# Rows of tokens through device memory in place of selection products, in a top-2-of-8 expert layer

## What was changed

The results of ranking give each token two row numbers, one for each of its experts. Two tables in device memory, `x_slots` and `y_slots`, have 128 rows for each expert and spare rows behind them. ScalarE's queue clears them during the Mamba-2 mixer. After the router, GpSimd's queue writes the token rows to `x_slots` by row number. Experts 1 to 7 load their 128 rows and TensorE transposes them (`turn_tokens`) in the place of the gather; expert 0 keeps the gather. Experts 0 to 6 store their results to `y_slots`; in the last expert GpSimd's queue gathers them by row number, four times 128 rows, and VectorE adds each with its weight (`take_back`). The last expert keeps the scatter. Some semaphores of the first layer are also joined into one, and the constants grow by five columns.

```diff
+BACK_AT = (8, 13, 18, 23)
...
+        rowf = sb("rowf", [TT, E])
+        rowm = sb("rowm", [TT, E])
+        slotf = sb("slotf", [TT, 2])
+        slot_of = sb("slot_of", [TT * 2], I32)
+        w_back = sb("w_back", [TT, 2])
+        x_slots = nc.dram_tensor("x_slots", (E * P + 2 * TT * P, D), F32).ap()
+        y_slots = nc.dram_tensor("y_slots", (E * P + 2 * TT * P, D), F32).ap()
...
+                if n == 2 and limit > 4:
+                    pool.wait_ge(sem("slots_cleared"), 32)
+                    pool.wait_ge(sem("slots_known"), 1)
+                    pool.wait_ge(sem("ln_done"), TT * 3)
+                    for t in range(TT):
+                        for c in range(2):
+                            pool.indirect_dma_start(x_slots[:, :], bass.IndirectOffsetOnAxis(slot_of[:, 2 * t + c:2 * t + c + 1], 0),
+                                                    x_tok[:, t, :], None).then_inc(sem("x_placed"), 16)
+                    pool.wait_ge(sem("oe_stored"), 32 * (E - 1))
+                    pool.wait_ge(sem("xg_made"), 2 * E + FIRST)
+                    for b in range(2 * TT):
+                        if b:
+                            pool.wait_ge(sem("rows_added"), b)
+                        pool.indirect_dma_start(xg_tok, None, y_slots[:, :], bass.IndirectOffsetOnAxis(slot_of[:, b:b + 1], 0)
+                                                ).then_inc(sem("rows_back"), 16)
...
+            act.wait_ge(sem("pool_set"), 2)
+            act.dma_start(x_slots[0:E * P, :].rearrange("(p r) (s c) -> p (r s) c", p=P, c=256),
+                          zerob[:, :].bitcast(F32).unsqueeze(1).to_broadcast([P, 4 * E, 256])).then_inc(sem("slots_cleared"), 16)
+            act.dma_start(y_slots[(E - 1) * P:, :].rearrange("(p r) (s c) -> p (r s) c", p=P, c=256),
+                          zerob[:, :].bitcast(F32).unsqueeze(1).to_broadcast([P, 4 * (1 + 2 * TT), 256])).then_inc(sem("slots_cleared"), 16)
...
+            def load_tokens(e, it):
+
+                act.dma_start(xg_tok, x_slots.rearrange("(e p) d -> e p d", p=P)[e]).then_inc(sem("xg_loaded"), 16)
...
+            y_rows = y_slots.rearrange("(e p) d -> e p d", p=P)
+
+            def output_copy(it):
+
+                act.wait_ge(piece_used, count(PPE, it, (CUT_E + stretch_end(True))))
+                act.wait_ge(sem("oe_stored"), count(32, it, 0))
+                for h in range(2):
+                    act.copy(oe[:, 512 * h:512 * h + 512], ps[:, 5 + h, :]).then_inc(sem("oe_hi_made"), 1)
+
+            def output_store(e, it, h):
+                act.wait_ge(sem("oe_hi_made"), count(2, it, h + 1))
+                cs = slice(512 * h, 512 * h + 512)
+                act.dma_start(y_rows[e][:, cs], oe[:, cs]).then_inc(sem("oe_stored"), 16)
...
+                        output_high(previous, stretch_end(True) - 1) if previous_e is None else output_copy(previous)
+                    if previous_e is not None and n in (START + 1, START + 2):
+                        output_store(previous_e, previous, n - START - 1)
...
+                    if n == HEAD_END and following_e is not None:
+                        load_tokens(following_e, it)
...
+            act.wait_ge(sem("x_placed"), 16 * 2 * TT)
             with act.Fori(0, E - 2, 2) as i:
-                expert_rest((i, 0), 0, (i, 1))
-                expert_head((i, 1), 1, (i, 0))
-                expert_rest((i, 1), 1, (i, 2))
-                expert_head((i, 2), 0, (i, 1))
-            expert_rest((0, E - 2), 0, (0, E - 1))
-            expert_head((0, E - 1), 1, (0, E - 2))
+                expert_rest((i, 0), 0, (i, 1), False, i + 1)
+                expert_head((i, 1), 1, (i, 0), i)
+                expert_rest((i, 1), 1, (i, 2), False, i + 2)
+                expert_head((i, 2), 0, (i, 1), i + 1)
+            expert_rest((0, E - 2), 0, (0, E - 1), False, E - 1)
+            expert_head((0, E - 1), 1, (0, E - 2), E - 2)
+            act.sem_inc(sem("G_copied"), E - 1)
+            act.wait_ge(sem("oe_stored"), 32 * (E - 1))
             expert_rest((0, E - 1), 1, None, True)
...
+            def take_back(b):
+
+                dve.wait_ge(sem("rows_back"), 16 * (b + 1))
+                t = b // 2
+                STT(yacc[:, t, :], xg_tok, w_back[:, t, b % 2:b % 2 + 1], yacc[:, t, :], ALU.mult, ALU.add
+                    ).then_inc(sem("rows_added"), 1)
+
+            def expert_head(it, odd, previous, previous_e, back=False):
                 for n in range(START, HEAD_END):
+                    if back and n - START in BACK_AT:
+                        take_back(BACK_AT.index(n - START))
...
+            link(STT(rowf[:, :, :], over_heads(iota8, TT), float(P), rank[:, :, :], ALU.mult, ALU.add))
+            link(TS(rowf[:, :, :], rowf[:, :, :], dump, None, ALU.subtract))
+            link(STT(rowf[:, :, :], rank[:, :, :], P - 0.5, rowf[:, :, :], ALU.is_lt, ALU.mult))
+            for c, oh in enumerate((oh1, oh2)):
+                link(TTO(rowm[:, :, :], rowf[:, :, :], oh[:, :, :], ALU.mult))
+                link(dve.tensor_reduce(slotf[:, :, c], rowm[:, :, :], AX, ALU.add))
+            link(STT(rowf[:, :, :], rank[:, :, :], P - 0.5, comb[:, :, :], ALU.is_lt, ALU.mult))
+            for c, oh in enumerate((oh1, oh2)):
+                link(TTO(rowm[:, :, :], rowf[:, :, :], oh[:, :, :], ALU.mult))
+                link(dve.tensor_reduce(w_back[:, :, c], rowm[:, :, 0:E - 1], AX, ALU.add))
+            link(STT(rowm[:, :, 0:2], slotf[:, :, :], 0.0, dump_of, ALU.is_equal, ALU.mult))
+            link(STT(slotf[:, :, :], slotf[:, :, :], dump, rowm[:, :, 0:2], ALU.add, ALU.add))
+            dve.tensor_copy(slot_of[:, :], slotf[:, :, :].rearrange("p t c -> p (t c)")).then_inc(sem("slots_known"), 1)
...
+                expert_rest((i, 0), 0, (i, 1), i, None, rank)
+                expert_head((i, 1), 1, None, None)
+                expert_rest((i, 1), 1, (i, 2), i + 1, None, rank)
+                expert_head((i, 2), 0, None, None)
+            expert_rest((0, E - 2), 0, (0, E - 1), E - 2, None, rank)
+            dve.sem_inc(sem("e_added"), 4 * (E - 1))
+            dve.sem_inc(sem("oe_lo_made"), 2 * (E - 1))
+            dve.sem_inc(sem("sel_rows_made"), E - 2)
+            select_rows(E - 1, (0, E - 1), rank)
+            expert_head((0, E - 1), 1, None, None, True)
...
+            def turn_tokens(it):
+
+                pe.wait_ge(sem("xg_loaded"), count(16, it, 0))
+                for q in range(2):
+                    for k in range(4):
+                        c = 4 * q + k
+                        last = pe.transpose(ps[:, 2 + q, k * P:(k + 1) * P], xg_tok[:, c * P:(c + 1) * P], ident)
+                    last.then_inc(sem("xg_made"), 1)
...
+                if j == 0 and main is None:
                     pe.wait_ge(sem("oe_lo_made"), count(2, it, FIRST))
+                elif j == 0 and main:
+                    pe.wait_ge(sem("oe_hi_made"), count(2, it, 0))
...
-                        gather(following)
+                        (turn_tokens if placed else gather)(following)
...
-                    if place(j - 1, 2) + 1 == PLACE_G:
+                    if place(j - 1, 2) + 1 == PLACE_G and not placed:
...
+            expert_head((0, 0), 0, None, 0)
             with pe.Fori(0, E - 2, 2) as i:
-                expert_rest((i, 0), 0, (i, 1))
-                expert_head((i, 1), 1, (i, 0))
-                expert_rest((i, 1), 1, (i, 2))
-                expert_head((i, 2), 0, (i, 1))
-            expert_rest((0, E - 2), 0, (0, E - 1))
-            expert_head((0, E - 1), 1, (0, E - 2))
+                expert_rest((i, 0), 0, (i, 1), False, True)
+                expert_head((i, 1), 1, None, 1)
+                expert_rest((i, 1), 1, (i, 2), False, True)
+                expert_head((i, 2), 0, None, 1)
+            expert_rest((0, E - 2), 0, (0, E - 1), False, True)
+            pe.sem_inc(sem("G_turned"), E - 1)
+            pe.sem_inc(sem("e_scattered"), 4 * (E - 1))
+            expert_head((0, E - 1), 1, None, 1)
```

More of the change, by code:

```diff
@@ L139 @@
 C_I8 = C_IOTA + P
-C_W = C_I8 + E
+C_DUMP = C_I8 + E
+C_W = C_DUMP + 1 + 2 * TT
 def shape_constants():
@@ L162, in shape_constants @@
     c[:, C_I8:C_I8 + E] = np.arange(E)[None, :]
+    c[:, C_DUMP] = E * P + r
+    c[:, C_DUMP + 1:C_W] = P * np.arange(2 * TT)[None, :]
     return c
@@ L234, in build @@
         G = sb("G", [TT, P], F32R)
+        with ExitStack() as by_row:
+            oe = by_row.enter_context(nc.sbuf_tensor("oe", [P, D], F32))[:, :]
+            xg_tok = by_row.enter_context(nc.sbuf_tensor("xg_tok", [P, D], F32))[:, :]
         oe_hi = sb("oe_hi", [2, 512], F32R)
@@ L258, in build @@
         iota8 = const[:, C_I8:C_I8 + E]
+        dump = const[:, C_DUMP:C_DUMP + 1]
+        dump_of = const[:, C_DUMP + 1:C_W].rearrange("p (t c) -> p t c", t=TT)
         def ssm_tap(k, j):
@@ L759, in _ @@
                 attention(lv, 1)
-            act.wait_ge(sem("dn_w"), 1)
```

(80 more changed lines are left out.)

## What the kernel has to compute

```python
def moe_swiglu(x, w_router, b_router, w_gate, w_up, w_down):
    logits = xt @ w_router + b_router
    top_val, top_idx = lax.top_k(logits, 2)
    gates = jax.nn.softmax(top_val, axis=-1)
    combine = jnp.sum(jax.nn.one_hot(top_idx, 8) * gates[..., None], axis=1)
    out = jnp.zeros(xt.shape)
    for e in range(8):                       # w_gate[e], w_up[e]: 1024 x 3584; w_down[e]: 3584 x 1024
        out = out + combine[:, e:e + 1] * swiglu(xt, w_gate[e], w_up[e], w_down[e])
    return out
```

## The kernel as it stood

| what | number |
|---|---|
| median of 3 runs | 1653.17 us (1651.53 to 1654.69) |
| the profiled execution's span | 1649.8 us |
| TensorE busy / VectorE / ScalarE | 1603.8 us (97%) / 1301.4 us (79%) / 970.0 us (59%) |
| chain that ended last, by engine | PE 88%, DVE 8%, ACT 2%, issue 1% |
| ScalarE cast of expert weights into `w_hi`, x252 | 482.7 us busy, 1915 ns each, 153.1 us idle before, 152.9 of them released by PE |
| VectorE low part of the same, x252 | 576.9 us busy, 2291 ns each, 81.3 us idle before, 77.1 of them released by ACT |
| expert weights, 336 pieces of 1 MB | 6.9 to 7.2 us from issue to landing |
| DMA in all | 441.04 MB, 267 GB/s over the span |

### Its profile

How to read it: one execution, slowest core, us unless ns; L and a number is a source line. 1 busy time by engine, 2 the same in 40 slices (tenths; PEclk the granted TensorE clock), 3 DMA queues, 4 the chain that set the end, 5 groups by cost and what they waited for, 6 DMA issues and landing times.

```text
span 1649.8 us, 22698 instructions
## 1 busy us (share of the span) xinstructions
PE 1603.8 (97%) x8869; PEld 1359.5 (82%) x8869; DVE 1301.4 (79%) x1094; ACT 970.0 (59%) x828; POOL 39.5 (2%) x35
## 2 busy tenths in 40 slices
PE   8989999999989999999999999999999999999996
PEld 7888599998989777888888888888888888888885
DVE  6676554457667777988998988998988998998996
ACT  4414244443444634777777777777767777777773
POOL 3000000002000010000000000000000000000000
PEclk9999999999999999999999999999999999999998
DMA  9150455555443018999999999999999999999991
GB/s 324 49 197 1 141 191 178 187 190 159 153 131 127 27 45 288 383 384 347 357 361 356 369 349 346 369 360 342 368 349 343 360 364 347 368 358 344 360 369 55
DMA packets 210895, 441.04 MB, mean 267 GB/s; under 512 B 7188, under 2 KB 57584, under 8 KB 210800
## 3 DMA queue, kind: packets, MB, share of 16 engines
q1 hardware_dynamic: 208800, 434.94, 73.9%
q10 hardware_dynamic: 1440, 4.26, 0.8%
q0 software_dynamic: 560, 0.48, 0.2%
HBM read 438.61 MB, written 1.05 MB: 266 GB/s over the span
## 4 chain that ended last, share of the span: by engine, by line
PE 88%; DVE 8%; ACT 2%; issue 1%; POOL 0%; DMA 0%; DVEq 0%; SPq 0%; ACTq 0%
PE ps L2222 18%; PE ps L2224 18%; PE ps L2223 18%; PE ps L1723 5%; PE ps L1724 5%; PE ps L1725 5%; PE ps L2217 2%; PE ps L1716 2%; PE ps L2247 1%; DVE w_lo L1051 1%; PE ps L2002 1%; PE ps L2003 1%; PE ps L2004 1%; DVE arena L1080 1%; ACT w_hi L659 1%
## 5 line engine op out<-in xcount | busy, mean ns | idle before, releaser
L1490 DVE TENSOR_TENSOR w_lo<-raw,w_hi 128x2048 fp32r<-128x2048 f32 x252 | 576.9, 2291 | 81.3 <-ACT w_hi L900 77.1
L900 ACT CAST w_hi<-raw 128x2048 fp32r<-128x2048 f32 x252 | 482.7, 1915 | 153.1 <-PE ps L2224 152.9
L2222 PE MATMUL ps<-w_hi,xg_hi 128*128 128x512 f32 x672 | 268.1, 399 | 2.4 <-issue 1.6
L2224 PE MATMUL ps<-w_hi,xg_lo 128*128 128x512 f32 x672 | 262.5, 391 | 0.0
L2223 PE MATMUL ps<-w_lo,xg_hi 128*128 128x512 f32 x672 | 261.6, 389 | 0.0
L1051 DVE TENSOR_TENSOR w_lo<-raw,w_hi 128x2048 fp32r<-128x2048 f32 (+1 forms) x72 | 168.5, 2346 | 116.0 <-ACT w_hi L659 116.0
L1723 PE MATMUL ps<-xT_hi,w_hi 128*128 128x256 f32 x768 | 219.6, 286 | 7.1 <-DVE arena L1372 6.8
L659 ACT CAST w_hi<-raw 128x2048 fp32r<-128x2048 f32 (+1 forms) x72 | 135.2, 1879 | 150.5 <-PE ps L1725 102.1
L1724 PE MATMUL ps<-xT_lo,w_hi 128*128 128x256 f32 x768 | 219.0, 285 | 0.0
L1725 PE MATMUL ps<-xT_hi,w_lo 128*128 128x256 f32 x768 | 218.9, 285 | 0.0
L1490 DVE TENSOR_TENSOR xT_lo<-raw,xT_hi 128x2048 fp32r<-128x2048 f32 x84 | 192.3, 2290 | 31.1 <-ACT xT_hi L900 31.1
(11 more groups left out here) (379 smaller groups left out, 2249.8 us busy)
## 6 DMA issues: line engine op xcount, KB each, us to landing
raw<-in_moe_w_gate SPq DMA_DIRECT2D x112, 1024.0 KB, 7.0
raw<-in_moe_w_up SPq DMA_DIRECT2D x112, 1024.0 KB, 7.2
raw<-in_moe_w_down SPq DMA_DIRECT2D x112, 1024.0 KB, 6.9
raw<-in_ssm_w_in SPq DMA_DIRECT2D x20, 1024.0 KB, 5.4
raw<-in_ffn_w_gate SPq DMA_DIRECT2D x11, 1024.0 KB, 5.4
raw<-in_ffn_w_up SPq DMA_DIRECT2D x11, 1024.0 KB, 5.3
raw<-in_ffn_w_down SPq DMA_DIRECT2D x11, 1024.0 KB, 4.8
raw<-in_even_w_in SPq DMA_DIRECT2D x10, 1024.0 KB, 13.4
```

The costliest lines, as they stand in the source:

```text
L900: act.copy(e_hi((n + 2 * odd) % CUT_E), raw[:, i, :]).then_inc(sem("hi_made"), 1)
L1490: TTO(e_lo(c), raw[:, n % RAW, :], e_hi(c).bitcast(F32), ALU.subtract).then_inc(lo_made, 1)
L2222: mm(out_ap, hi, whi, start=start, stop=False)
L2224: return mm(out_ap, lo, whi, start=False, stop=stop)
```

## A guess before measuring

TensorE, busy without a gap, was taken to bound the expert stage, with DMA the open question. 1653.2 - 32.5 + 4 + 1 + 2 = 1627.7, so 1628 us was predicted, 8 times in 10 between 1618 and 1645.

## Measured

The kernel now needs 1.6% less time.

The changed kernel takes 1627.01 us (median of 4 runs, 1623.04 to 1632.74) against 1652.38 us before (4 runs beside them, 1651.53 to 1654.69): a ratio of 0.9844, 95% interval 0.9823 to 0.9866, or 25.4 us less. The profiled execution is the quickest of the four, 1621.2 us in its span against 1649.8.

The account below looks back on a forecast made before the run.

Parts of the forecast that it names:

- The saving of each expert: TensorE, experts 1 to 7: gather, scatter and selection turns leave, eight transposes come; net 4.65 us each, 32.5 us for seven.
- The row numbers on VectorE: Before the first expert, where TensorE waits for VectorE: 15 small added operations at 0.27 us each cost 4 us.
- The clears: Clearing the tables where DMA queues are nearly idle: issuing it on ScalarE costs 1 us.
- DMA: Expert stage: placing 2 MB of rows in the fullest stretch and the last expert's four row gathers cost 2 us together.
- the strongest way to a slower kernel: Expert stage: 359 GB/s is already the engines' limit, 11.5 MB more cost 32 us, about 1690 us; slower given 0.08.

## Afterwards

### Why the prediction was right

**Main cause.** TensorE is the engine that the expert stage waits for, and the change takes work from it that it can't hide: one expert went from 123.56 to 118.48 us, and seven of them gave 34.2 us (29.38 for six and 4.79 for the last). With the same number of products put back on TensorE, their results unused and everything else as changed, an expert took 124.17 us and the kernel 1669.8 us against 1627.0. VectorE and ScalarE were relieved in that kernel too, so their lighter load is not the main cause: the products put back, less the eight transposes that stayed beside them, weigh 4.82 of the 5.08 us that an expert gained.

**The saving of each expert** was put at 4.65 us: the gather (3.57 us), the scatter (1.7) and the turns of the selection (0.25) out, eight transposes (0.88) in. The transposes came out at 0.87. In all it was 5.08 us in an undisturbed expert and 4.88 on the average of seven; put back, the products weighed 5.69 us, of which the gather is 3.57, so scatter and turns were 2.12 us and not 1.95. Another 0.26 us of the gain isn't traced. The average is lower because TensorE's idle time at the two turns of the expert loop rose from 1.61 to 2.68 us. The term was 32.5 us and measured 34.2.

**The row numbers on VectorE** were put at 4 us for 15 operations of 0.27 us. They fill 3.09 us, 0.21 each, and TensorE's wait ahead of the first expert grew by 3.07 us (0.48 to 3.55). The place was right, the size a little large.

**The clears** were put at 1 us, because the DMA queues are nearly idle there. That was the term sized worst. No engine waited for a transfer there; the issuing engine was the point: the second clear held ScalarE for 8.10 us, and the exponentials that TensorE waited for stood behind it. TensorE stood idle for 5.26 us, and its granted clock was 0.54 in the six microseconds behind that (1.00 before the change). From ScalarE's last copy ahead of the exponentials to the first expert's gather the kernel took 116.58 us in place of 112.15, so the term measured 4.43 us. With the same clears issued by SyncE in the first layer that stretch took 112.15 us again, and the median fell from 1627.01 to 1624.26 us, though the runs of the two overlap at the fast end (1623.30 to 1624.90 and 1623.04 to 1632.74). Only 2.75 of the 4.43 us show where the first gather begins (644.55 in place of 641.80 us), since the profile of the changed kernel was 1.68 us ahead when it came to that copy; why is not shown.

**DMA** was given 2 us for the placing of 2 MB of rows and the gathers of the last expert, and as the strongest way to a slower kernel the chance that the 359 GB/s of before was all the engines give. Neither cost shows: from the gather of expert 0 to the rows of expert 1 the changed kernel lost 2.82 us, less than the 3.09 of the row numbers alone (one selection's turns fell away there too), and the last stretch got shorter by 4.79 us with its four gathers in it. The 359 GB/s was what TensorE's pace asked for. The changed kernel moves 387 in the same stretch, the double of its row traffic 394 at the same time (1626.76 us), and only eight more copies of 0.5 MB an expert met a limit, at 398 to 399 GB/s, where the casts waited for weights and the kernel took 1661.2 us. "DMA: Bandwidth & Descriptors" of the Trainium skill, in "Where 436 GB/s comes from", says that for transfers between device memory and SBUF the memory side binds at about 358 GB/s for a core; under "Measured (HBM→SBUF, 128 partitions, SWDGE, issued from GpSimd)" the same page takes that as a core's share when both cores of a pair stream, and here one core runs alone. These runs measure 40 more, so the measurement decides; by the 358 alone the change would have looked hopeless.

**The sum.** 32.5 less 7 was forecast, 25.5 us; the medians show 25.4. Part of the closeness is luck: in the profile the experts gave 1.7 us more and DMA cost 2 us less than forecast, the row numbers 0.9 less and the clears 3.4 more, and the profile was 1.7 us ahead when it came to the clears, for which no term stands. The profiled execution is also the quickest of its four, 4.0 us below their median.

### What to carry to other kernels

A high DMA share beside a busy compute engine does not say which of them sets the pace: read what the casts or loads wait for, and find the fullest stretch of the same trace, which shows what the transfer engines can give at the least. Products that only move or select rows are worth moving to DMA when TensorE sets the pace, up to that rate and no further; here 3% were left. A large DMA right behind another can hold its issuing engine, for 8.10 us here, even where no one waits for the transfer itself, so issue it from a queue that nobody waits for.

### What the runs showed of the hardware

Two clears with 1 KB source rows, 4 MB and then 2.5 MB, behave very differently at issue: 0.65 and 8.10 us on ScalarE's queue, 0.67 and 12.91 us on SyncE's. The second seems to wait until the first has drained far enough; that is a reading of the two durations and wasn't tried with other sizes. The main page of the Trainium skill, "Trainium Kernel Development and Optimization", says under "Key Constraints" that DMAs issued from the queues of several engines all run on the same 16 DMA engines, and that issuing from several at once only saves the sequencer's issue time. Here it was that time that counted: with the clears off ScalarE's queue, and earlier, the median fell by 2.75 us.

The weight transfers take longer to land as the rate nears the limit: 6.9 to 7.2 us before, 7.6 to 8.3 after, 8.4 to 8.9 with doubled rows and 15.0 to 15.4 with eight copies more, while those copies themselves landed in 7.2 us on ScalarE's queue.

TensorE's granted clock in the 20 us around the first expert's start (660 to 680 us) was 1.00 in the profile of the change, 0.91 with the doubled rows and 0.83 with the early clears, a part of the stretch at 1.2 in place of 2.4 GHz after TensorE had stood idle waiting for VectorE. In all three it had stood idle equally long, 3.54 to 3.56 us, so that idle time alone doesn't decide whether the clock falls. From the gather of expert 0 to the rows of expert 1 the three took 115.52, 116.85 and 118.02 us. In the mixer the clock fell behind 5.26 us of idle time in the profile of the change: 0.54 from 541 to 547 us.
